# Two output projections of a three-block network: the first three output tiles made together, step by step

## The chip, the cores and the metric

One program on one core of a Trainium2 chip. The time is the device time of one execution in microseconds (us). The engines are TensorE (PE; PEld is its weight load), VectorE (DVE), ScalarE (ACT), GpSimd (POOL) and SyncE (SP), which issues the DMA transfers.

## The reference

Three transformer-like blocks are run one after the other on one sequence of 512 positions and 1024 features in float32. The change touches two matrix products of them, both 1024 x 1024, each followed by a residual addition and an RMS norm:

```python
        # second block
        merged = gates[:, :, 0] * (branches[0] @ branch_proj[l, 0])
        for i in range(1, N_BRANCH):
            merged = merged + gates[:, :, i] * (branches[i] @ branch_proj[l, i])
        h = h + merged @ w_out[l]
        u = rms_norm(h, ffn_norm_g[l])
        gate, val = _split(causal_dwconv(u @ ffn_up[l], ffn_conv_w[l], ffn_conv_b[l]), (D_FF, D_FF))
...
    # third block, end of the forgetting attention
    o = jnp.concatenate(outs, axis=1).reshape(bsz, seq, D_MODEL)
    return o @ w_o
...
        h = h + mix
        hn = rmsnorm(h, ffn_norm_g[i])
        h = h + conv_gated_ffn(hn, ffn_w_gate[i], ffn_w_up[i], ffn_conv_w[i],
                               ffn_conv_b[i], ffn_w_down[i])
```

## The kernel before

Activations lie with features on the 128 partitions and the 512 positions along the free axis. So a 1024-wide product is made of `DT` = 8 output tiles of 128 x 512, each contracted in 8 steps (k = 0 to 7) of 128 features.

**Split operands.** Every float32 operand is kept as two fp32r halves, hi (the rounded value) and lo (the rest). A step of the contraction is three matmuls into the tile's PSUM bank: hi x hi, lo x hi and hi x lo (`Ring.products`, line 363). A tile is 24 matmuls.

**The ring of weights.** All weights pass through one ring (`Ring`, from line 256). A piece is the weights of one output tile, 128 x 1024, 512 KB. SP loads it into one of `RAW` = 2 raw buffers (`load`, line 302); the load of piece s waits until piece s - 2 is parted. ACT rounds it into w_hi (`round`, line 325) in one of `SLOTS` = 3 slots; this waits until the load has landed and until piece s - 3 is used, as that one has the slot. Then w_lo = w_raw - w_hi is made (`rest`, line 331), by POOL in the stage of the second merge, by DVE in the last stage; after that the piece is parted. TensorE waits for "parted" at a piece's first step, and the last matmul of its last step marks it used. The first two pieces of a stage are parted by the stage before, where both know of each other.

**Linear and its order.** `Linear` (line 1498) runs a product. Each tile has one of `BANKS` = 6 PSUM banks in turn. `tensor` issues tile after tile, each with all its steps; with `together` = n above 1, the first n pieces are issued step by step instead: step 0 of each of them, then step 1 of each, and so on, after which the rest follow tile after tile. `fresh` makes the matmuls wait for each operand's tile k at the first use of it. On ACT and DVE the order is one loop over the pieces: the epilogue of tile t, then the rounding (ACT) or the rest (DVE) of the piece three further on.

```python
    def scalar(self, act):
        for s, t, p in self.pieces:
            if s + 1 == self.ends[t]:
                self.act_epilogue(act, t)
            self.flow.ring.round(act, s + Ring.SLOTS)
```

**Residual.** `Residual` (line 1782) is a `Linear` whose epilogue adds the tile to x (DVE, line 1813), makes its hi half (ACT, line 1797) and its square (ACT, line 1806), its lo half (DVE, line 1819) and, from tile 1 on, adds the square to a sum (DVE, line 1827). The sum of all eight goes to a root (`Root`, line 1836), with one matmul after the first piece of the next product.

**The two places.** In `mixer_end` (line 3413, stage s3) `wo2` is the output projection of the second block. Its operand `merged` comes from `mg`, a `MergeLast` (line 3064) just ahead of it on every engine, whose epilogue on DVE takes four operations a tile; the last of them (line 3083) writes merged_lo. In `last_ffn` (line 3534, stage s4) `wo` is the output projection of the forgetting attention; its operand y_fox is written in the stage before, and its first two pieces are parted there. Elsewhere three products already run with `together=3`: `att0` in the first block's end, `f2u` and `low`.

Of the kernel before, what the change touches and what calls it, by code (L numbers as in the profile page):

```python
# [22 lines left out]
DT = D // P  # L23
# [88 lines left out]
class Stage:  # L112


    def __init__(self, nc, name):
        self.nc, self.name, self.stack, self.tiles, self.sems = nc, name, ExitStack(), ExitStack(), []
# [98 lines left out]
class Ctx:  # L215
# [9 lines left out]
    def col(self, name, i=0, n=1):  # L225
        at = COLUMN_AT[name] + i
        return self.column[:, bass.ds(at, n)]
# [1265 lines left out]
def row_pieces(bank, x, source, kt):  # L1493
    return [Piece(bank, x, source[:, k0 * P:min(k0 + DT, kt) * P], min(DT, kt - k0), k0, k0 == 0, k0 + DT >= kt)
            for k0 in range(0, kt, DT)]
# [286 lines left out]
class Residual(Linear):  # L1782


    def __init__(self, flow, name, w_d, src, kt, x, squares, sq, g=None, pair=None, gf=None, squares_f=None, landed=None):
        super().__init__(flow, name, [row_pieces(0, src, w_d[t], kt) for t in range(DT)])
        self.landed = landed
        self.x, self.squares, self.sq, self.g, self.pair, self.gf, self.squares_f = x, squares, sq, g, pair, gf, squares_f
        self.made, self.hid, self.squared, self.summed = (self.sem(n) for n in ("made", "hid", "squared", "summed"))
        self.per = 2 if gf else 1  # L1790
        if pair is not None:
            pair.comes(flow.done, self.first)
# [1620 lines left out]
def mixer_end(c, a, x, xn, y, y_s, part, gates, merged, hidden, w, m, mixed, hidden0, rs, kept, box, forget, following):  # L3413
# [3 lines left out]
    with Stage(nc, "s3") as st:  # L3417
        f = Flow(c, st, on_pool=True)
        y_n, raw2, raw3, raw4, raw5 = y.view(), xn.view(), xn.view(), xn.view(), xn.view()
        col = lambda name, at=0: (lambda k: c.col(name, at + k))  # L3420
# [3 lines left out]
        x_back = [st.sem(f"x_back{k}") for k in range(DT)]  # L3424
        last_gates = Scaled(f, "gt3", a["mg2_w"][6:, 3, :, 0:D], xn, 2, gates[1][:, 2:4, :], tmp=w.pad[:, 2:4, 2:], func=ACT.Sigmoid)
        mg = MergeLast(f, "mg3", a["mg2_w"][:, 3], y_n, 4, [gates[t // 4][:, t % 4, :] for t in range(DT)], part, merged, last_gates)
        wo = Residual(f, "wo2", a["wo2"], merged, DT, x, w.squares, w.sq, col("ffn2_g"), raw2, landed=x_back)
        root2 = Root(f, "rn2", wo, w.squares, rs, DT - 1)
        up = ConvGLU(f, "f3u", a["f3_up"], raw2, hidden, FT, rs, w.pad, w.gate, w.conv,
                     lambda i, t: c.col("ffn2_cw", i * 2 * FT + t), col("ffn2_cb"),  # L3430
# [103 lines left out]
def last_ffn(c, a, x, xn, y, hidden, w, rs, out_d):  # L3534

    nc = c.nc
    with Stage(nc, "s4") as st:
        f = Flow(c, st)
        finished, stored = st.sem("finished"), st.sem("stored")
        raw = xn.view()  # L3540
        wo = Residual(f, "foxo", a["fox_o"], y, DT, x, w.squares, w.sq, lambda k: c.col("ffn3_g", DT + k), raw)
        root = Root(f, "n1", wo, w.squares, rs, DT - 1)
        up = ConvGLU(f, "g1u", a["g1_up"], raw, hidden, 16, rs, w.pad, w.gate, w.conv,
                     lambda i, t: c.col("ffn3_cw", 48 + i * 16 + t), lambda t: c.col("ffn3_cb", 16 + t))
        down = Residual(f, "g1d", a["g1_down"], hidden, 16, x, w.squares, w.sq)
        root_f = Root(f, "fin", down, w.squares, rs, DT - 1)
        c.ring.follow([])
        with nc.Block() as block:  # L3548
            @block.sync
            def _(sp):  # L3550
                c.ring.load_from(sp, c.ring.base)
                for k in range(DT):
                    sp.wait_ge(finished, k + 1)
                    sp.dma_start(out_d[:, k, :], x[:, k, :]).then_inc(stored, 16)
                sp.wait_ge(stored, 16 * DT)

            @block.tensor
            def _(pe):
                wo.tensor(pe)
                up.tensor(pe, {0: root.tensor})  # L3560
                down.tensor(pe)
                root_f.tensor(pe)

            @block.scalar
            def _(act):
                q = InOrder(act, f.achain)
                c.ring.round_first(act)
                wo.scalar(act)
                root.scalar(act, q)
                up.scalar(act)  # L3570
                down.scalar(act)
                root_f.scalar(act, q)

            @block.vector
            def _(dve):
                q = InOrder(dve, f.dchain)
                f.rest_first(dve)
                q(dve.memset(w.pad[:, :, 0:2], 0.0))
                wo.vector(dve, q)
                root.vector(dve)  # L3580
                up.vector(dve, q)
                down.vector(dve, q)
                root_f.vector(dve)
                for k in range(DT):
                    dve.scalar_tensor_tensor(x[:, k, :], x[:, k, :], c.col("fin3_g", k), rs[:, :], ALU.mult,  # L3585
                                             ALU.mult).then_inc(finished, 1)


def build(nc, a, out_d):

    with ExitStack() as keep:
# [14 lines left out]
        with ExitStack() as blocks:  # L3606
# [81 lines left out]
            with ExitStack() as s:  # L3688
                sb("held3", [P, 2 * FT * S], s)
                w = Scratch(lambda n, shape: sb(f"{n}3", shape, s))  # L3690
                mixer_end(c, a, x, xn, y_0, y_s, part, gates, merged, hidden, w, m, mixed, hidden0, rs, kept, box_a, box_a[:, 3, :],
                          [a["fox_w"][1, :, m, :] for m in range(3)] + [a["fox_w"][2, :, 0, :]])
# [3 lines left out]
            with ExitStack() as s:  # L3696
                hidden = pair("hidden41", 2 * DT, s)
                w = Scratch(lambda n, shape: sb(f"{n}4", shape, s))
                last_ffn(c, a, x, xn, y, hidden, w, rs, out_d)
# [144 lines left out]
```

## Time and profile before

| | |
|---|---|
| median of 3 runs | 3968.62 us (3967.27 to 3974.47) |
| the profiled execution | 3969.19 us |
| its span, first to last instruction | 3967.3 us |
| granted TensorE clock, mean of the span | 0.983 |
| PE busy | 96% of the span, 18060 matmuls |
| PEld, DVE, ACT, POOL busy | 78%, 47%, 34%, 26% |
| DMA | 312.42 MB, mean 79 GB/s |

A timeline lists instructions by their start; in square brackets stands how long the engine had been idle before and what ended that, an engine with the tile and line, or a DMA. Starts of matmuls that follow each other at full pace are about 0.23 us apart, though each lasts some 0.39 us, since they are pipelined. w_raw, w_hi and w_lo are the ring's buffers, s_acc the PSUM banks of `Linear`, xn the pair that `Residual` writes, conv and gate the buffers of its squares. PEclk is the granted clock, 1.00 for the 2.4 GHz level and 0.5 for the 1.2 GHz level.

### The profile page before, as it was taken

Reading aid. Unit: us, or ns where it says so; the run is one execution under the profiler, and the core shown is the slowest. Engines: PE = TensorE matmul, PEld = TensorE weight load, DVE = VectorE, ACT = ScalarE, POOL = GpSimd, SP = SyncE. Lnnn points to the kernel's source line nnn. Section 1 sums busy time; section 2 is a strip of 40 time slices with the busy share of each in tenths; the row PEclk is TensorE's granted clock in tenths of the full one; section 3 lists DMA queues with packets and bytes.
Section 4 is the critical chain, followed back from the end, with each engine's and each line's share of the span. In section 5 each row is a group of like instructions: output and inputs, shape, how many; then the busy total and the mean of one; then the engine's idle time right before and its main releaser. Section 6 shows DMA issues by size and latency. Waiting matters only on the chain. (4 is left out here: it accounts for less than half of the span.)

```text
span 3967.3 us, 44735 instructions
## 1 busy us (share of the span) xinstructions
PE 3795.7 (96%) x18060; PEld 3113.0 (78%) x18060; DVE 1849.5 (47%) x2793; ACT 1341.5 (34%) x2165; POOL 1036.4 (26%) x540
## 2 busy tenths in 40 slices
PE   9999989999999989999899998999999999999998
PEld 7887778887788858878777777888788888787886
DVE  3334653334533355555434545774324363333663
ACT  2223553332322243322333333433333333344332
POOL 0000235551000000001435554554344444431000
PEclk9999999999999999999989999999999999999999
DMA  4232112222222320000212223233332233211232
GB/s 151 96 96 80 48 44 74 80 80 80 85 96 95 97 82 27 27 27 18 69 53 70 80 80 98 97 99 96 100 94 86 93 99 98 70 54 53 96 96 85
DMA packets 90077, 312.42 MB, mean 79 GB/s; under 512 B 10384, under 2 KB 11152, under 8 KB 89616
## 3 DMA queue, kind: packets, MB, share of 16 engines
q1 hardware_dynamic: 89872, 309.56, 24.6%
q8 instruction: 144, 2.36, 0.2%
q14 instruction: 61, 0.50, 0.0%
HBM read 305.29 MB, written 4.19 MB: 78 GB/s over the span
## 5 line engine op out<-in xcount | busy, mean ns | idle before, releaser
L331 POOL TENSOR_TENSOR w_lo<-w_raw,w_hi 128x1024 fp32r<-128x1024 f32 (+1 forms) x353 | 854.6, 2422 | 567.3 <-ACT w_hi L325 546.1
L363 PE MATMUL s_acc<-xn_hi,w_hi 128*128 128x512 f32 x1824 | 717.4, 393 | 36.6 <-DVE xn_lo L1778 16.1
L363 PE MATMUL s_acc<-xn_lo,w_hi 128*128 128x512 f32 x1824 | 712.8, 391 | 0.0
L363 PE MATMUL s_acc<-xn_hi,w_lo 128*128 128x512 f32 x1824 | 712.2, 390 | 0.0
L325 ACT ACTIVATE w_hi<-w_raw 128x1024 fp32r<-128x1024 f32 (+2 forms) x421 | 434.0, 1032 | 602.8 <-PE s_acc L363 501.5
L350 POOL CAST w_hi<-w_raw 128x1024 fp32r<-128x1024 f32 (+1 forms) x167 | 176.3, 1056 | 1595.5 <-DVE w_lo L331 877.8
L331 DVE TENSOR_TENSOR w_lo<-w_raw,w_hi 128x1024 fp32r<-128x1024 f32 (+1 forms) x235 | 283.2, 1205 | 362.4 <-ACT w_hi L325 361.6
L363 PEld LDWEIGHTS s_acc<-xn_hi,w_hi 128*128 128x128 f32 x1824 | 344.2, 189 | 113.6 <-DVE xn_lo L1778 17.7
L363 PEld LDWEIGHTS s_acc<-xn_lo,w_hi 128*128 128x128 f32 x1824 | 344.6, 189 | 72.0 <-issue 1.2
L363 PEld LDWEIGHTS s_acc<-xn_hi,w_lo 128*128 128x128 f32 x1824 | 344.2, 189 | 72.1
L363 PE MATMUL s_acc<-hidden_hi,w_hi 128*128 128x512 f32 x784 | 305.0, 389 | 0.0
L363 PE MATMUL s_acc<-hidden_lo,w_hi 128*128 128x512 f32 x784 | 305.0, 389 | 0.0
L363 PE MATMUL s_acc<-hidden_hi,w_lo 128*128 128x512 f32 x784 | 305.0, 389 | 0.0
L363 PE MATMUL rw_b<-xn_hi,w_hi 128*128 128x512 f32 x600 | 250.8, 418 | 2.8 <-DVE part L2399 1.8
L363 PE MATMUL rw_b<-xn_lo,w_hi 128*128 128x512 f32 x600 | 237.0, 395 | 0.0
L363 PE MATMUL rw_b<-xn_hi,w_lo 128*128 128x512 f32 x600 | 236.8, 395 | 0.0
L363 PEld LDWEIGHTS s_acc<-hidden_lo,w_hi 128*128 128x128 f32 x784 | 147.1, 188 | 30.6
L363 PEld LDWEIGHTS s_acc<-hidden_hi,w_hi 128*128 128x128 f32 x784 | 147.1, 188 | 30.5
L363 PEld LDWEIGHTS s_acc<-hidden_hi,w_lo 128*128 128x128 f32 x784 | 147.1, 188 | 30.5
L1813 DVE TENSOR_TENSOR x<-x,s_acc 128x512 f32<-128x512 f32 x48 | 33.0, 687 | 278.8 <-PE s_acc L363 278.8
L363 PE MATMUL hg_b<-xn_hi,w_hi 128*128 128x512 f32 x352 | 143.3, 407 | 12.8 <-ACT gates_h L2386 5.2
L363 PEld LDWEIGHTS rw_b<-xn_hi,w_hi 128*128 128x128 f32 x600 | 115.1, 192 | 32.5 <-issue 6.7
(640 smaller groups left out, 6458.5 us busy)
## 6 DMA issues: line engine op xcount, KB each, us to landing
w_raw<-in_f_up SPq DMA_DIRECT2D x132, 512.0 KB, 3.7
w_raw<-in_mg_w SPq DMA_DIRECT2D x64, 512.0 KB, 3.6
w_raw<-in_g_up SPq DMA_DIRECT2D x64, 512.0 KB, 3.6
w_raw<-in_f_down SPq DMA_DIRECT2D x48, 512.0 KB, 3.5
w_raw<-in_hg_w SPq DMA_DIRECT2D x32, 512.0 KB, 3.9
w_raw<-in_g_down SPq DMA_DIRECT2D x32, 512.0 KB, 3.7
w_raw<-in_fox_w SPq DMA_DIRECT2D x24, 512.0 KB, 3.6
w_raw<-in_f_down SPq DMA_DIRECT2D x24, 384.0 KB, 3.1
```

The lines of the kernel that those rows point to most:

```text
L325: act.activation(hi, raw, ACT.Copy).then_inc(self.rounded, 1)
L331: eng.tensor_tensor(lo, raw, value, ALU.subtract).then_inc(self.parted, 1)
L350: pool.tensor_copy(hi, raw).then_inc(self.rounded, 1)
L363: last = pe.matmul(out, w[:, slot, tile_cols(k)], v[:, k0 + k, :], start=start and k == 0 and n == 0, stop=stop and k == kt - 1 and n == 2)
L1813: made = dve.tensor_tensor(x[:, t, :], x[:, t, :], self.acc(t), ALU.add)
```

## The change

`Residual` takes an argument `together` and hands it to `Linear`; `wo2` and the attention's `wo` are built with `together=3`. So at both places the first three of the eight tiles are issued step by step.

```diff
@@ -1782,8 +1782,9 @@
 class Residual(Linear):
 
 
-    def __init__(self, flow, name, w_d, src, kt, x, squares, sq, g=None, pair=None, gf=None, squares_f=None, landed=None):
-        super().__init__(flow, name, [row_pieces(0, src, w_d[t], kt) for t in range(DT)])
+    def __init__(self, flow, name, w_d, src, kt, x, squares, sq, g=None, pair=None, gf=None, squares_f=None, landed=None,
+                 together=1):
+        super().__init__(flow, name, [row_pieces(0, src, w_d[t], kt) for t in range(DT)], together)
         self.landed = landed
@@ -3424,7 +3425,7 @@
-        wo = Residual(f, "wo2", a["wo2"], merged, DT, x, w.squares, w.sq, col("ffn2_g"), raw2, landed=x_back)
+        wo = Residual(f, "wo2", a["wo2"], merged, DT, x, w.squares, w.sq, col("ffn2_g"), raw2, landed=x_back, together=3)
@@ -3538,7 +3539,7 @@
-        wo = Residual(f, "foxo", a["fox_o"], y, DT, x, w.squares, w.sq, lambda k: c.col("ffn3_g", DT + k), raw)
+        wo = Residual(f, "foxo", a["fox_o"], y, DT, x, w.squares, w.sq, lambda k: c.col("ffn3_g", DT + k), raw, together=3)
```

Only TensorE's order changes; ACT, DVE, POOL and SP keep theirs. TensorE at `wo2` before, the last two steps of tile 0 and the first of tile 1. The semaphore in the waits besides w_parted is the stage's `done`, which counts finished tiles (the program lends its name from an earlier stage):

```order
L363 MATMUL s_acc<-merged_hi,w_hi 128x512 [waits att_exped]
L363 MATMUL s_acc<-merged_lo,w_hi 128x512
L363 MATMUL s_acc<-merged_hi,w_lo 128x512
L363 MATMUL s_acc<-merged_hi,w_hi 128x512 [waits att_exped]
L363 MATMUL s_acc<-merged_lo,w_hi 128x512
L363 MATMUL s_acc<-merged_hi,w_lo 128x512
L363 MATMUL s_acc<-merged_hi,w_hi 128x512 [waits w_parted,att_exped]
L363 MATMUL s_acc<-merged_lo,w_hi 128x512
```

TensorE at `wo2` now, from its first matmul: step 0 of tiles 0, 1 and 2, then step 1 of tile 0:

```order
L363 MATMUL s_acc<-merged_hi,w_hi 128x512 [waits att_exped,w_parted]
L363 MATMUL s_acc<-merged_lo,w_hi 128x512
L363 MATMUL s_acc<-merged_hi,w_lo 128x512
L363 MATMUL s_acc<-merged_hi,w_hi 128x512 [waits w_parted,att_exped]
L363 MATMUL s_acc<-merged_lo,w_hi 128x512
L363 MATMUL s_acc<-merged_hi,w_lo 128x512
L363 MATMUL s_acc<-merged_hi,w_hi 128x512 [waits w_parted,att_exped]
L363 MATMUL s_acc<-merged_lo,w_hi 128x512
L363 MATMUL s_acc<-merged_hi,w_lo 128x512
L363 MATMUL s_acc<-merged_hi,w_hi 128x512 [waits att_exped]
```

The waits for the pieces of tiles 1 and 2 have moved from the 25th and 49th matmul to the 4th and 7th; the one for the operand of step 7 from the 22nd to the 64th.

TensorE in the attention's projection, from the stage's first matmul, now; before, of these rows only the first matmul has a wait, and the next two for w_parted stand at the 25th and the 49th:

```order
L3558 UNCONDITIONAL_BRANCH [waits barrier_Pool_Activation_PE_DVE_SP_release]
L363 MATMUL s_acc<-y_fox_hi,w_hi 128x512 [waits w_parted]
L363 MATMUL s_acc<-y_fox_lo,w_hi 128x512
L363 MATMUL s_acc<-y_fox_hi,w_lo 128x512
L363 MATMUL s_acc<-y_fox_hi,w_hi 128x512 [waits w_parted]
L363 MATMUL s_acc<-y_fox_lo,w_hi 128x512
L363 MATMUL s_acc<-y_fox_hi,w_lo 128x512
L363 MATMUL s_acc<-y_fox_hi,w_hi 128x512 [waits w_parted]
```

Here, too, the second and third piece are asked for at the 4th and the 7th matmul; the wait for the fourth piece stays at the 73rd in both places.

## Rows read from the trace of the kernel before

**Rows 1.** Page, part 1: busy us, share of the span, instructions.

```profile
PE 3795.7 (96%) x18060; PEld 3113.0 (78%) x18060; DVE 1849.5 (47%) x2793; ACT 1341.5 (34%) x2165; POOL 1036.4 (26%) x540
```

**Rows 2.** Timeline of all engines, second merge: start us, us, engine, line, operation, [idle before].

```profile
2431.19 5.70 POOL L331 TENSOR_TENSOR w_lo<-w_raw,w_hi 128x1024 fp32r<-128x1024 f32 x2 [3.60 <-ACT w_hi L325]
...
2434.94 0.40 PE L363 MATMUL s_acc<-merged_hi,w_hi 128*128 128x512 f32 x1
...
2437.65 1.06 ACT L325 ACTIVATE w_hi<-w_raw 128x1024 fp32r<-128x1024 f32 x1 [5.30 <-DMA w_raw<-in_wo]
...
2438.79 2.63 POOL L331 TENSOR_TENSOR w_lo<-w_raw,w_hi 128x1024 fp32r<-128x1024 f32 x1 [1.90 <-ACT w_hi L325]
2438.82 0.39 PE L363 MATMUL s_acc<-merged_hi,w_lo 128*128 128x512 f32 x1
...
2441.73 0.69 DVE L3083 TENSOR_TENSOR merged_lo<-gates_late,merged_hi 128x512 fp32r<-128x512 f32 x1
...
2442.48 0.50 PE L363 MATMUL s_acc<-merged_hi,w_hi 128*128 128x512 f32 x1 [3.27 <-DVE merged_lo L3083]
```

**Rows 3.** The same timeline, end of tile 0 and what follows.

```profile
2443.29 0.39 PE L363 MATMUL s_acc<-merged_hi,w_hi 128*128 128x512 f32 x1
...
2443.49 0.69 DVE L1813 TENSOR_TENSOR x<-x,s_acc 128x512 f32<-128x512 f32 x1 [1.06 <-PE s_acc L363]
...
2444.21 0.72 ACT L1797 ACTIVATE xn_hi<-x,column 128x512 fp32r<-128x512 f32 x1 [5.50 <-DVE x L1813]
...
2444.84 0.61 ACT L1806 ACTIVATE conv<-x 128x512 f32<-128x512 f32 x1
...
2445.36 1.04 ACT L325 ACTIVATE w_hi<-w_raw 128x1024 fp32r<-128x1024 f32 x1
...
2446.47 2.40 POOL L331 TENSOR_TENSOR w_lo<-w_raw,w_hi 128x1024 fp32r<-128x1024 f32 x1 [5.05 <-ACT w_hi L325]
```

**Rows 4.** Timeline of DVE, second merge, additions of tiles 1 and 2.

```profile
2450.56 0.69 DVE L1813 TENSOR_TENSOR x<-x,s_acc 128x512 f32<-128x512 f32 x1 [4.84 <-PE s_acc L363]
...
2456.00 0.69 DVE L1813 TENSOR_TENSOR x<-x,s_acc 128x512 f32<-128x512 f32 x1 [2.61 <-PE s_acc L363]
```

**Rows 5.** Timeline of all engines, attention's projection, start and end of tile 0.

```profile
3645.67 1.23 DVE L331 TENSOR_TENSOR w_lo<-w_raw,w_hi 128x1024 fp32r<-128x1024 f32 x1 [1.45 <-ACT w_hi L325]
...
3646.71 0.63 PE L363 MATMUL s_acc<-y_fox_hi,w_hi 128*128 128x512 f32 x1
...
3651.72 0.39 PE L363 MATMUL s_acc<-y_fox_hi,w_hi 128*128 128x512 f32 x1
...
3651.99 0.69 DVE L1813 TENSOR_TENSOR x<-x,s_acc 128x512 f32<-128x512 f32 x1 [5.07 <-PE s_acc L363]
...
3653.86 1.04 ACT L325 ACTIVATE w_hi<-w_raw 128x1024 fp32r<-128x1024 f32 x1
...
3654.93 1.23 DVE L331 TENSOR_TENSOR w_lo<-w_raw,w_hi 128x1024 fp32r<-128x1024 f32 x1 [0.71 <-ACT w_hi L325]
```

**Rows 6.** Timeline of PE, a group of three tiles elsewhere, and the fourth.

```profile
399.94 0.39 PE L363 MATMUL s_acc<-xn_hi,w_lo 128*128 128x512 f32 x1
401.53 0.47 PE L363 MATMUL s_acc<-xn_hi,w_hi 128*128 128x512 f32 x1 [1.20 <-DVE w_lo L331]
```

**Rows 7.** Timeline of DVE, the same place.

```profile
400.16 1.23 DVE L331 TENSOR_TENSOR w_lo<-w_raw,w_hi 128x1024 fp32r<-128x1024 f32 x1 [0.33 <-ACT w_hi L325]
```

**Rows 8.** Windows: stretch, length, busy us of PE, PEld, DVE, ACT, POOL, PEclk, DMA, GB/s.

```profile
401.50:407.50 6.00, 5.69 (x24) 4.42 (x24) 3.75 (x5) 1.06 (x1) 0.00 (x0) 1.00 0.53 175
...
2412.30:2418.30 6.00, 5.94 (x19) 4.75 (x20) 3.19 (x4) 1.26 (x2) 3.15 (x4) 0.72 0.58 183
...
929.50:935.50 6.00, 5.92 (x15) 4.67 (x16) 0.92 (x2) 0.60 (x2) 0.00 (x0) 0.54 0.21 76
...
2443.60:2447.00 3.40, 3.40 (x10) 2.63 (x9) 1.32 (x2) 2.19 (x3) 0.53 (x1) 0.51 0.19 77
```

**Rows 9.** Timeline of PE, a wait for weights ahead of the second merge.

```profile
2412.36 0.50 PE L363 MATMUL s_acc<-y_hi,w_hi 128*128 128x512 f32 x1 [2.68 <-POOL w_lo L331]
```

## The prediction

> **What bounds the kernel now.** I read the shares of busy time first: TensorE is busy for 96% of the span [rows 1], so the time is TensorE's work plus what it waits. The change adds no matmul and removes none. It can therefore only change how long TensorE waits at the two projections, and how fast TensorE's clock runs there; both are read from timelines of those two places. In the first, the reader is to see which halves of the weights are there when the matmuls ask for them, and one wait for the right operand [rows 2]. Then, from the last matmul of tile 0 on, what has to happen until the weights of tile 3 stand in the slot that tile 0 leaves [rows 3, 5]. The pace of a tile comes from two additions that follow each other [rows 4]: 2456.00 - 2450.56 = 5.44 us for 24 matmuls, 0.227 us each. So a step of three matmuls takes 0.68 us, and the six matmuls that come behind tile 0's last in the new order take 1.36 us. Profile rows say what a matmul's end adds: a tile's addition starts 0.20 us (second merge) and 0.27 us (attention) after the next matmul's start [rows 3, 5].
>
> **Second merge, the first three tiles.** Before, tile 0 issues seven steps, then waits for merged_lo of its last step: the matmul before the wait starts at 2438.82, the one after at 2442.48, which is 3.66 us, or 3.43 more than the pace [rows 2]. In the new order the second step asks for tile 1's halves of the weights, at 2434.94 instead of a whole tile later. GpSimd makes two tiles' w_lo in one unbroken stretch from 2431.19 to 2436.89 [rows 2]; the second is tile 1's. From the end of a w_lo to the matmul I take 0.14 us, from the nearest such wait (401.53 against 400.16 + 1.23) [rows 6, 7]. The wait is then 2436.89 + 0.14 - 2434.94 = 2.09 us. The third step starts asking at 2437.03 + 0.68 = 2437.71, and tile 2's w_lo is ready at 2438.79 + 2.63 = 2441.42, since its load had landed only for a rounding at 2437.65 [rows 2]; none of this stands behind TensorE, so the change doesn't hurry it. That wait is 2441.56 - 2437.71 = 3.85 us. The last operand (2441.73 + 0.69 = 2442.42) is then asked for only some 13 us later and costs nothing. Balance: 2.09 + 3.85 - 3.43 = **+2.5 us**. The wait for the operand is exchanged for a longer one for weights.
>
> **Second merge, tile 3.** A slot of the ring is given back by the last matmul of its tile. Three slots are all held by the three tiles, and come free 0.68 us apart at the very end. ScalarE rounds tile 3's weights only after tile 0's epilogue, as it stands behind it on its queue. From the addition to the end of w_lo it took 2446.47 + 2.40 - 2443.49 = 5.38 us [rows 3]; before, 10.9 us of the two other tiles covered it. Now 1.36 us cover it: 0.20 + 5.38 + 0.14 - 1.36 = **+4.4 us**. Tile 4's halves follow some 2.4 us after tile 3's, one GpSimd pass [rows 3], under the 5.44 us of tile 3, so I expect one such wait and no train of them. Each of tiles 5 to 7 is again refilled under two tiles.
>
> **Attention, tiles 0 to 2.** All operands are there before this stage starts, so nothing is gained. Tile 2's w_lo is made on VectorE until 3645.67 + 1.23 = 3646.90, and the third step would start at 3646.71 [rows 5]: 3646.90 + 0.14 - 3646.71 = **+0.3 us**.
>
> **Attention, tile 3.** The same refill, with VectorE's shorter w_lo: 3654.93 + 1.23 - 3651.99 = 4.17 us, so 0.27 + 4.17 + 0.14 - 1.36 = **+3.2 us** [rows 5]. Tile 4 needs about the same again on the same two engines, 4.2 us from tile 1's addition, which starts when tile 3's w_lo ends; with 5.44 us of tile 3 before it, some 1.2 us remain, so I take nothing. The kernel already has one group of three tiles with a fourth behind it: at 401.53 TensorE had waited 1.20 us for w_lo there [rows 6], with no epilogue ahead of the rounding. That wait is the rule of the sum, 1.36 us subtracted included.
>
> **The clock.** The wait for merged_lo was followed by a stretch at a granted clock of 0.51, the 1.2 GHz level [rows 8]. Tile 1 took 2450.56 - 2443.49 = 7.07 us for that, 1.63 more than tile 2 [rows 3, 4]. The wait of 2.68 us for a w_lo [rows 9] was followed by six microseconds at 0.72; the 1.20 us wait by 1.00 [rows 8]. The new waits at either tile 3 are above 2.68, so I charge **+1.6 us at each**, and at the second merge's start 1.6 before and 1.6 after. The bounds are nothing at all, as after 1.20 us, and 2.8 us, as in the six microseconds at 0.54 ((1 - 0.54) x 6) [rows 8]. The Trainium skill, "TensorE: Matmul & The Clock Gate", section "Loop structure matters more than you think", says that a nest that runs all contraction steps of one output tile back to back keeps the array's clock up, and one that waits before a tile's matmuls lets it fall. By that rule the sum is 13.7; were the clock to hold everywhere, 8.8.
>
> **Sum.** Second merge 2.5 + 4.4 + 1.6 = 8.5; attention 0.3 + 3.2 + 1.6 = 5.1 (5.2 unrounded); together **+13.7 us**. The profiled execution took 3969.19 us (span 3967.3), so 3982.9. It lies 0.57 us above the median of the runs shown (3968.62), against which I give 3982.3, 0.34% slower. A measurement of this kernel can tell about 0.2%, 7.9 us, from no change: the bound is 3976.6. Both places end ahead of a root that needs all eight tiles, and then TensorE goes on with the next product; I see nothing later that would give the time back.
>
> **Rivals.**
> *The clock holds.* The drop after tile 3's waits doesn't come, and the one that was there goes with the operand's wait: 13.7 - 1.6 - 1.6 - 1.6 = 8.8, so 3977.4. For it: the 1.20 us wait lost nothing. Against it: 2.68 us did.
> *Not slower: the refill is covered.* Place: the wait ahead of tile 3. If tile 3's halves were ready when tile 2 ends, the price there, 4.4 + 1.6 and 3.2 + 1.6, falls away, and 13.7 - 10.9 = 2.8 us stay: 3971.4, no change that can be told. It decides at 1.36 us: the refill must not take longer than the six matmuls. Speaking for it: between tiles 1 and 7 no wait for a refill shows before. Against it: 5.7 and 4.6 us by the rows, and the wait of 1.20 us of a shorter one. The Trainium skill, "Perfetto Trace Analysis", section "Optimizing Tensor Performance", advises turning independent groups through different PSUM banks, so that reading out one overlaps the next group's matmuls; by it these three banks' epilogues would be covered and the time would be this rival's. The trace agrees for tiles that end 5.44 us apart [rows 4]; no row shows it for three that end together.
> *Longer.* The clock stays low longer at the three waits (2.8 instead of 1.6 each, +3.5), and GpSimd needs 2.85 us for a w_lo (5.70 for two [rows 2]) instead of 2.40: 13.7 + 3.5 + 0.45 = 17.6, so 3986.2.
> *Faster.* All that the change can take away is the operand's wait with its clock, 3.43 + 1.63 = 5.1 us, 0.13%. Even with every new wait at zero this is within 0.2%.
>
> **How the numbers follow.** The forecast gets 0.66, the longer case 0.14, the holding clock 0.12 (it lies 0.8 us above the bound, so I count half of it as slower), the covered refill 0.07, anything faster 0.01. Slower is 0.66 + 0.14 + 0.06 = 0.86, same 0.06 + 0.07 = 0.13, faster 0.01. The range goes from 3976.0, under the holding clock, to 3986.5, over the longer case; it leaves out the covered refill, and what measurement and mixtures add.
>
> **What would show it.** In the profile after: at the second merge no wait for merged_lo, and two for GpSimd's w_lo of about 2 and 3.8 us at the second and third step; then, after 72 matmuls, one of about 4.2 us for w_lo ahead of tile 3. In the attention's projection one of about 3.1 us for VectorE's w_lo at the same place. Behind each of the long ones matmuls at 0.42 us for some 3 us. Tiles 4 to 7 run without waits. The forecast is wrong if tile 3 starts within a microsecond of tile 2's last matmul, if tile 4 waits too, or if weights of tile 2 at the second merge are there before 2441.

## The result and the profile after

The changed kernel takes 3981.95 us (median of 8 runs, 3979.60 to 3988.92). Beside it, on the same chip, the kernel before took 3971.44 us (8 runs, 3967.27 to 3974.47). The ratio is 1.0028, 95% interval 1.0017 to 1.0038: slower by 7 to 15 us. The profiled execution took 3981.35 us with a span of 3979.5.

First the two stretches as wholes, from a product's first matmul to the first of the next product, in the windows view (stretch, length, busy us of PE, PEld, DVE, ACT and POOL, PEclk, DMA share, GB/s). Before, the second merge's projection and the attention's:

```profile
2434.10:2483.00 48.90, 45.56 (x193) 37.20 (x193) 21.83 (x27) 16.43 (x22) 21.97 (x9) 0.97 0.30 97
...
3644.50:3689.80 45.30, 45.25 (x193) 37.27 (x193) 23.50 (x29) 16.43 (x22) 0.00 (x0) 0.96 0.27 83
```

And after:

```profile
2432.20:2488.80 56.60, 48.11 (x193) 38.57 (x192) 27.16 (x31) 16.38 (x22) 22.39 (x9) 0.91 0.26 83
...
3650.90:3701.10 50.20, 47.14 (x193) 38.02 (x194) 23.24 (x29) 16.44 (x22) 0.00 (x0) 0.93 0.23 75
```

The first is 7.7 us longer, the second 4.9: 12.6 us, where the spans differ by 12.2. The same 192 matmuls take more time in both, at a lower mean clock. What TensorE waited for at the merge stands in its timeline after, which answers to [rows 2]:

```profile
2435.12 0.47 PE L363 MATMUL s_acc<-merged_hi,w_hi 128*128 128x512 f32 x1 [2.05 <-POOL w_lo L331]
...
2438.34 0.77 PE L363 MATMUL s_acc<-merged_hi,w_hi 128*128 128x512 f32 x1 [2.27 <-POOL w_lo L331]
...
2455.41 0.39 PE L363 MATMUL s_acc<-merged_hi,w_lo 128*128 128x512 f32 x1
2459.97 0.55 PE L363 MATMUL s_acc<-merged_hi,w_hi 128*128 128x512 f32 x1 [4.17 <-POOL w_lo L331]
```

The wait for merged_lo is gone. The 4th and the 7th matmul wait for GpSimd's second halves of tiles 1 and 2. The 73rd, tile 3's first, starts 4.56 us after the one before it, 4.33 more than the pace of 0.23. Here is what happens in that time, all engines, after, which answers to [rows 3]:

```profile
2454.48 0.69 DVE L1814 TENSOR_TENSOR x<-x,s_acc 128x512 f32<-128x512 f32 x1 [12.04 <-PE s_acc L363]
...
2455.20 0.72 ACT L1798 ACTIVATE xn_hi<-x,column 128x512 fp32r<-128x512 f32 x1 [19.82 <-DVE x L1814]
...
2455.83 0.61 ACT L1807 ACTIVATE conv<-x 128x512 f32<-128x512 f32 x1
...
2456.35 1.04 ACT L325 ACTIVATE w_hi<-w_raw 128x1024 fp32r<-128x1024 f32 x1
...
2457.47 5.13 POOL L331 TENSOR_TENSOR w_lo<-w_raw,w_hi 128x1024 fp32r<-128x1024 f32 x2 [19.28 <-ACT w_hi L325]
...
2459.97 0.55 PE L363 MATMUL s_acc<-merged_hi,w_hi 128*128 128x512 f32 x1 [4.17 <-POOL w_lo L331]
```

It is the chain of before, operation by operation, from the addition over first half, square and rounding to GpSimd's second half. Nothing in it is slower. Only the 10.9 us of matmuls that lay over it are now 1.36. GpSimd had been idle for 19.28 us before it: the ring had stood still, full, while three tiles ran. At the attention the same, after, which answers to [rows 5]:

```profile
3668.08 0.69 DVE L1814 TENSOR_TENSOR x<-x,s_acc 128x512 f32<-128x512 f32 x1 [14.72 <-PE s_acc L363]
...
3669.95 1.04 ACT L325 ACTIVATE w_hi<-w_raw 128x1024 fp32r<-128x1024 f32 x1
3671.02 1.23 DVE L331 TENSOR_TENSOR w_lo<-w_raw,w_hi 128x1024 fp32r<-128x1024 f32 x1 [0.72 <-ACT w_hi L325]
...
3672.30 0.80 PE L363 MATMUL s_acc<-y_fox_hi,w_hi 128*128 128x512 f32 x1 [2.98 <-DVE w_lo L331]
```

The clock behind the waits, after, in windows:

```profile
2438.30:2443.20 4.90, 4.87 (x12) 3.88 (x13) 3.96 (x7) 0.00 (x0) 0.00 (x0) 0.51 0.32 107
2443.20:2455.40 12.20, 12.20 (x55) 10.10 (x54) 0.69 (x1) 0.20 (x1) 0.00 (x0) 1.00 0.00 0
2460.00:2463.70 3.70, 3.70 (x10) 2.88 (x11) 3.70 (x3) 0.00 (x0) 2.59 (x1) 0.54 0.55 151
...
3672.30:3675.40 3.10, 3.10 (x7) 2.48 (x8) 2.20 (x4) 2.19 (x3) 0.00 (x0) 0.51 0.53 169
```

Behind all three, TensorE ran at the 1.2 GHz level for 3.1 to 4.9 us. The second window lies within the three tiles: matmuls into three banks in turn run at the 2.4 GHz level and 0.23 us apart, as tile after tile does. The order itself costs nothing.

### The profile page after: what moved, and what is told of

Same layout as the page of the kernel before. It is cut to its first block and busy times, and to the rows that moved or that the text cites. A ratio compares the mean times of both kernels' runs of the same rounds, so it can differ in the third digit from the quotient of the medians.

```text
span 3979.5 us, 44735 instructions
## 1 busy us (share of the span) xinstructions
PE 3801.8 (96%) x18060; PEld 3118.4 (78%) x18060; DVE 1850.6 (47%) x2793; ACT 1343.6 (34%) x2165; POOL 1035.8 (26%) x540
```

## Experiments

Three theories. **Refill**, the prediction's: the loss is the wait for tile 3's weights at either place, with the clock behind it. **Order**: accumulating in three banks in turn is slower as such. **Start**: the second and third piece are asked for too early. The windows above speak against order already. All ratios are to runs of the kernel before on the same chip.

**The merge alone.** The attention's `together=3` is taken out.

> Only the second merge's projection keeps three tiles together; the attention's is issued tile after tile again. Refill theory (the loss is the wait for tile 3's weights at either place, with the drop of the clock behind it): the merge keeps a wait of 4.3 us ahead of tile 3 and slow matmuls behind it, the attention shows no wait before tile 3, and the time is 5 us below the change's and 6 us above before. Rival, order (three accumulations in turn run at a slower pace): each place loses in proportion to its interleaved matmuls, so half of 11 us stays, 5.5 us, with no wait needed for it. Rival, start (the loss is that the second and third piece are asked for too early): all of the loss is at the merge, where the waits of 2.2 and 2.5 us stand, and the time stays at the change's.

Measured: 3977.64 us, ratio 1.0016 (1.0007 to 1.0026). The merge's product took 56.5 us from its first matmul to the next product's, and the attention's 45.21, with no wait ahead of tile 3. The wait at the merge is the change's:

```profile
2461.18 0.60 PE L363 MATMUL s_acc<-merged_hi,w_hi 128*128 128x512 f32 x1 [4.16 <-POOL w_lo L331]
```

The refill theory's split holds. Start is out as the whole cause, since some 4 us went with the attention.

**The attention alone.** The merge's `together=3` is taken out.

> Only the attention's projection keeps three tiles together. Refill theory: a wait of 3.1 us ahead of tile 3 of the attention's projection, some 8 matmuls at the half clock behind it, and 5 us above before. Order: 5.5 us above before, spread over the 72 matmuls. Start: the early asks cost 0.1 to 0.3 us in this place, so no more than that above before.

Measured: 3976.99 us, ratio 1.0015 (1.0006 to 1.0024); the attention's product took 49.88 us against 45.25 before. Two rows of the timeline at the merge, in before's order, and the attention's tile 3:

```profile
2442.71 0.77 PE L363 MATMUL s_acc<-merged_hi,w_hi 128*128 128x512 f32 x1 [3.19 <-DVE merged_lo L3084]
...
2445.22 0.80 PE L363 MATMUL s_acc<-merged_hi,w_hi 128*128 128x512 f32 x1 [0.89 <-DVE merged_lo L3084]
...
3668.65 0.79 PE L363 MATMUL s_acc<-y_fox_hi,w_hi 128*128 128x512 f32 x1 [2.97 <-DVE w_lo L331]
```

The early asks cost next to nothing here, and still 4.6 us are lost: start is out at this place. The first two rows show something else. In before's own order the merge's operand was late twice here (the product took 50.89 us, not 48.83). The size of that stall varies from one execution to the next.

**Half of the steps together.** Steps 0 to 3 of the three tiles in turn, then each tile's other four.

```diff
-            for k in range(head[0][2].kt):
+            some = head[0][2].kt if self.name not in ("wo2", "foxo") else 4
+            for k in range(some):
                 for s, t, p in head:
                     piece(s, t, p, [k])
+            if some < head[0][2].kt:
+                for s, t, p in head:
+                    piece(s, t, p, range(some, p.kt))
```

> Three tiles together for steps 0 to 3 only, at both places; then steps 4 to 7 of tile 0, of tile 1, of tile 2. The second and third piece are asked for as early as in the change, but tile 0 ends 5.4 us before tile 2. Refill theory: 24 matmuls behind tile 0's last cover the chain of 5.7 or 4.6 us but for 0.2 to 0.3 us, so no wait above 0.5 us ahead of tile 3 at either place, no slow matmuls there, and a time 10 us below the change's, within 3 us of before. Order: half of the interleaved matmuls, so half of the loss, 5.5 us above before. Start: the same time as the change's.

Measured: 3973.42 us, ratio 1.0009 (1.0000 to 1.0018), 8.5 us below the change. The attention's product is back at 45.24 us with no wait. At the merge 50.95 us, and ahead of tile 3 only this:

```profile
2462.87 0.47 PE L363 MATMUL s_acc<-merged_hi,w_hi 128*128 128x512 f32 x1 [0.15 <-POOL w_lo L331]
```

The early asks stood as in the change (2.27 - 0.23 and 2.66 - 0.23 us over the pace at the 4th and 7th matmul). So what is left of the merge's loss, 2.1 us over before, is theirs with the clock behind them, less the operand's wait, and 0.3 us ahead of tile 3. The large part went with the cover alone: no engine did less work.

**The refill ahead of the epilogue.** For tile 0's slot, ScalarE's rounding is issued ahead of tile 0's epilogue, and at the attention VectorE's making of the second half, too (at the merge GpSimd makes it, and has no epilogue).

```diff
+    def scalar(self, act):
+        if self.together == 1:
+            return super().scalar(act)
+        head = self.pieces[:self.together]
+        self.flow.ring.round(act, head[0][0] + Ring.SLOTS)
+        for s, t, p in self.pieces:
+            self.act_epilogue(act, t)
+            if t:
+                self.flow.ring.round(act, s + Ring.SLOTS)
```

and `vector` alike, with `dve_epilogue` and with `self.flow.rest` in place of the rounding.

> Three tiles together at both places, but ScalarE rounds tile 3's weights, and VectorE or GpSimd makes their second half, ahead of tile 0's epilogue instead of behind it. Refill theory: the addition, the first half and the square (0.69 + 0.72 + 0.62 us, 1.9 us to the start of the rounding) leave the chain, so the wait ahead of tile 3 falls from 4.3 to about 2.5 us at the merge and from 3.1 to about 1.3 us at the attention, the latter with no drop of the clock behind it: about 5 us below the change's time. Order and start: the wait's length plays no part, and the time is the change's.

Measured: 3978.05 us, ratio 1.0016 (1.0007 to 1.0026), 3.9 us below the change, where some 5 were expected. The waits ahead of tile 3, and, new, ahead of tile 4 (two rows for the merge, two for the attention):

```profile
2461.78 0.47 PE L363 MATMUL s_acc<-merged_hi,w_hi 128*128 128x512 f32 x1 [2.37 <-POOL w_lo L331]
2467.63 0.47 PE L363 MATMUL s_acc<-merged_hi,w_hi 128*128 128x512 f32 x1 [0.16 <-POOL w_lo L331]
...
3670.54 0.50 PE L363 MATMUL s_acc<-y_fox_hi,w_hi 128*128 128x512 f32 x1 [1.18 <-DVE w_lo L331]
3676.77 0.50 PE L363 MATMUL s_acc<-y_fox_hi,w_hi 128*128 128x512 f32 x1 [0.50 <-DVE w_lo L331]
```

Over the pace that is 2.52 and 1.34 us ahead of tile 3, against 2.5 and 1.3 expected. Neither was followed by a slow clock:

```profile
2461.70:2465.10 3.40, 3.31 (x15) 2.79 (x16) 2.61 (x5) 2.19 (x3) 0.01 (x1) 1.00 0.51 154
3670.50:3673.90 3.40, 3.36 (x15) 2.79 (x16) 1.93 (x3) 1.89 (x4) 0.00 (x0) 1.00 0.51 154
```

**The chain one operation longer.** The change, with tile 0's square made twice.

```diff
             else:
+                if self.together == 3:
+                    act.activation(self.sq[:, 1, :], self.x[:, t, :], ACT.Square)
                 out = out[:, :]
```

> The change, with tile 0's square made twice on ScalarE (once into a buffer that is overwritten later), so that the rounding of tile 3's weights starts one operation later at both places; squares start 0.52 us ahead of what follows them. Refill theory: the wait ahead of tile 3 grows by 0.5 us at either place, from 4.3 to 4.85 and from 3.1 to 3.65 us over the pace. Order and start: it stays as it was. The time of one look can't tell 1 us.

Measured: 3989.14 us in a single run. The 73rd matmul starts 5.08 us after the 72nd at the merge and 3.88 at the attention, which is 4.85 and 3.65 over the pace, both as expected to the hundredth.

```profile
2464.74 0.77 PE L363 MATMUL s_acc<-merged_hi,w_hi 128*128 128x512 f32 x1 [4.69 <-POOL w_lo L331]
...
3679.62 0.79 PE L363 MATMUL s_acc<-y_fox_hi,w_hi 128*128 128x512 f32 x1 [3.49 <-DVE w_lo L331]
```

Taking operations out of the chain shortened the wait by their time, and putting one in lengthened it by its time. The chain is the cause of the wait.

**Two tiles, six steps.** At the merge steps 0 to 5 of tile 0, then of tile 1, then the last two of either, with `together=2`; the attention as before.

```diff
+            if self.name == "wo2":
+                for ks in (range(6), range(6, DT)):
+                    for s, t, p in head:
+                        piece(s, t, p, ks)
...
```

> At the merge alone: steps 0 to 5 of tile 0, steps 0 to 5 of tile 1, steps 6 and 7 of tile 0, steps 6 and 7 of tile 1, then tile after tile; the attention tile after tile as before. Refill theory: the second piece is asked for 4.1 us after the first, not 0.7, the third only after 48 matmuls, the last operand 8.2 us after the start instead of 4.8, and tile 3 has 6.8 us of matmuls between tile 0's end and its own start against a chain of 5.7. So no wait above 1 us anywhere in the 192 matmuls, no slow ones, 44 to 45 us for the product where before took 48.8, and a time 4 to 5 us below before, about 0.1%. Order: 36 matmuls are taken out of their turn, so 2 us above before. Start: the second piece is still asked for before tile 0 is done, so the same as before or a little above.

Measured: 3966.05 us, ratio 0.9987 (0.9978 to 0.9996), 5.9 us below before. The merge's product took 44.91 us, with no slow matmul and one wait; it is for the operand of step 7, not for weights, and at 1.10 us idle a little above the 1 us expected:

```profile
2443.86 0.50 PE L363 MATMUL s_acc<-merged_hi,w_hi 128*128 128x512 f32 x1 [1.10 <-DVE merged_lo L3088]
```

**Two tiles together.** The change with `together=2` at both places, and at the merge alone.

> The change with two tiles together instead of three, at both places; the third slot of the ring then holds tile 2's weights while the pair runs. Refill theory: at the merge one wait of 1.2 to 2.2 us for the second piece at the fourth matmul, none for an operand, none ahead of tile 2, and ahead of tile 3 none above 0.3 us (5.44 + 0.68 us of matmuls against a chain of 5.7); 45 to 47 us for the product. At the attention 45.2 us as before. The time is 0 to 3 us below before. Order: 96 instead of 144 interleaved matmuls, so 7 us above before. Start: the fourth matmul still waits, so a third to a half of the change's loss, 4 to 5 us above before.

Measured: 3962.44 us, ratio 0.9977 (0.9965 to 0.9988); the merge's product 45.07 us, the attention's 45.23. The merge as a whole, and its one wait:

```profile
2430.50:2475.60 45.10, 43.80 (x194) 35.99 (x193) 27.63 (x29) 16.50 (x22) 22.11 (x9) 1.00 0.34 105
```

```profile
2432.73 0.47 PE L363 MATMUL s_acc<-merged_hi,w_hi 128*128 128x512 f32 x1 [1.30 <-POOL w_lo L331]
```

PEclk is 1.00 over all of it. The product's gain is 48.83 - 45.07 = 3.8 us; the time fell by more than that, and more than the 0 to 3 us expected.

At the merge alone, with the attention tile after tile:

> Two tiles together at the second merge alone, the attention's projection tile after tile as before. Refill theory: the pair's gain was all at the merge, so as in the run with two tiles at both places: 45 us for the merge's product, no slow matmuls, one wait of 1 to 2.3 us for the second piece; the attention 45.2 us. By that the time is 4 us below before, 3967 to 3969, and what lay beyond 4 us in the run with two tiles at both places was spread of the executions. Rival: two tiles together give something at the attention, too, or after it; then this kernel is 4 to 5 us slower than the one with two tiles at both places, and the attention's product there must be the shorter one.

Measured: 3967.75 us, ratio 0.9995 (0.9986 to 1.0004), products 44.69 and 45.18 us. The attention's product is the same with and without the pair, so the 5 us between the two medians have no place there. Both were run once more, beside each other:

> Two tiles together at both places, the same kernel as before under a new name, beside the one with two tiles at the merge alone on the same chip. The products took 45.07 and 45.23 us here, 44.69 and 45.18 us there, so nothing in either place tells the two apart. Refill theory: both at the same time within 2 us, some 4 us below before, and the 5 us between their first medians were spread. Rival, the pair gives something at the attention: 5 us between them again.

> Two tiles together at the merge alone, again. Refill theory: within 2 us of the kernel with two tiles at both places. Rival: 5 us above it.

Measured: 3966.67 us, ratio 0.9992 (0.9983 to 1.0000), and 3964.66 us, ratio 0.9992 (0.9983 to 1.0000). The two agree, so I put the first difference down to spread. Two tiles at the merge are worth some 4 us against before by the timelines, 0.1%, which the timings show at the edge of what they can tell, and about 15 us against the change.

## Why the prediction was right

The sum was 13.7 us against the profiled execution; the two products lengthened by 7.8 and 4.8 us (56.64 - 48.83 and 50.08 - 45.25, matmul start to matmul start), 12.6 together. The medians differ by 10.5. Term by term, over the pace:

| term | predicted | profile after |
|---|---|---|
| merge, waits of tiles 1 and 2 | 2.09 + 3.85 | 2.20 + 2.45 |
| merge, operand's wait taken away | 3.43 | 3.43 |
| merge, clock at the start, after less before | 0 | 0.7 |
| merge, wait ahead of tile 3 | 4.4 | 4.33 |
| merge, clock behind it | 1.6 | 1.7 |
| attention, tile 2's piece | 0.3 | 0.1 |
| attention, wait ahead of tile 3 | 3.2 | 3.13 |
| attention, clock behind it | 1.6 | 1.5 |

The clock's rows are worked out from the windows: length times (1 - PEclk), 3.70 x 0.46 and 3.10 x 0.49, and at the merge's start 4.90 x 0.49 = 2.4 against 3.40 x 0.49 = 1.7 before [rows 8].

**What held.** "A slot of the ring is given back by the last matmul of its tile", and three of them come free at the very end: both waits came at their place and within 0.1 us of their size, and two experiments moved them by the size of what was taken out or put in. One wait and no train of them, too: tile 4 did not wait. The clock fell behind each long wait. So the rival that the clock holds is out, and so is the one that the refill is covered; half of the steps together shows what would have been needed for the latter, 5.4 us of matmuls behind tile 0's last instead of 1.36. The rule that a nest which waits ahead of a tile's matmuls lets the clock fall (the Trainium skill, "TensorE: Matmul & The Clock Gate", section "Loop structure matters more than you think") agrees with the windows: 0.51 to 0.54 behind three waits. It did not come true behind every wait: with the refill ahead of the epilogue, waits of 2.37 and 1.18 us left the clock at 1.00. The advice to turn through PSUM banks (the Trainium skill, "Perfetto Trace Analysis", section "Optimizing Tensor Performance") was met here with three banks, and still the reading out was not covered: it mattered how far apart the groups end, and which weights wait behind the epilogue.

**What was mis-sized.** The wait for tile 2's piece at the merge, "3.85 us", was 2.45. I took it from the one execution of before, and said that nothing in it stands behind TensorE. That is so, but the wait hangs on when the loads land. In the execution of before, tile 0's own weights were late: the load let ScalarE round them only at 2430.05, and the product's first matmul, at 2434.17, stood 1.26 us behind the last one of `mg`, 1.03 more than the pace. The profile names no releaser for it; by half of GpSimd's stretch of 5.70 us [rows 2] tile 0's w_lo ended about 2434.04, an estimate. Before:

```profile
2430.05 1.06 ACT L325 ACTIVATE w_hi<-w_raw 128x1024 fp32r<-128x1024 f32 x1 [4.18 <-DMA w_raw<-in_wo]
...
2434.17 0.47 PE L363 MATMUL s_acc<-merged_hi,w_hi 128*128 128x512 f32 x1 [0.87 <-issue]
```

After, tile 0's weights were rounded at 2427.36, and the first matmul had no wait. The last row is tile 2's w_lo:

```profile
2427.36 1.06 ACT L325 ACTIVATE w_hi<-w_raw 128x1024 fp32r<-128x1024 f32 x1 [1.21 <-DMA w_raw<-in_wo]
...
2428.50 2.39 POOL L331 TENSOR_TENSOR w_lo<-w_raw,w_hi 128x1024 fp32r<-128x1024 f32 x1 [0.99 <-ACT w_hi L325]
...
2432.24 0.39 PE L363 MATMUL s_acc<-merged_hi,w_hi 128*128 128x512 f32 x1
...
2435.46 2.73 POOL L331 TENSOR_TENSOR w_lo<-w_raw,w_hi 128x1024 fp32r<-128x1024 f32 x1 [0.48 <-ACT w_hi L325]
```

Tile 2's load waits until tile 0's piece is parted, which is when tile 0's w_lo ends. That was 1.35 us ahead of the first matmul after (2430.89), and by the estimate 0.13 us ahead of it before. So tile 2's w_lo was ready 5.95 us behind the first matmul after (2438.19), and 7.25 us behind it before (2441.42). "Weights of tile 2 at the second merge are there before 2441" was named as a sign that the forecast is wrong, and it came true. It strikes this term, and not the waits ahead of tile 3, which hang on other rows.

The load of tile 2 has a spread of its own, too. With three tiles together the 7th matmul waited 2.45, 2.44 (the merge alone), 2.43 (half of the steps), 3.31 (refill first) and 4.96 us (square twice) over the pace. In the last, ScalarE stood for 4.69 us until the load of tile 2 had landed:

```profile
2439.58 1.06 ACT L325 ACTIVATE w_hi<-w_raw 128x1024 fp32r<-128x1024 f32 x1 [4.69 <-DMA w_raw<-in_wo]
```

The range had no bound for this. The operand's wait that the change takes away varies as well: in before's order it was 3.43 us in one execution, and 3.35 with a second one of 0.89 us idle behind it in the run with the attention alone. So the waits at the start of the merge, a loss of 2.5 us by the sum, are a loss of 1.2 by these two profiles (2.20 + 2.45 - 3.43), and would come out otherwise with others. The clock at the merge's start made up for part of it: I had put 1.6 us before and 1.6 after, and it was 1.7 and 2.4. The forecast rested on tile 3 and stood for that reason. Added unrounded, its terms give 13.6 us, not 13.7; the 8.8 us of the holding clock follow from that, as 13.7 less three times 1.6 would be 8.9.

A part of the match is luck: the 3982.3 us were given against a median of 3968.62 from 3 runs. The runs beside the change have 3971.44. The difference of 10.5 us is below the 13.7 given, while the time itself is met to 0.4 us.

## What to carry to other kernels

Working through several output tiles step by step hides a late operand, but it holds one weight slot for each of them until the end, and gives all back at once; keep one slot fewer in the group than the ring has, or end the tiles far enough apart to cover the whole refill. Count into the refill everything that stands ahead of the rounding on its queue, here a tile's epilogue. Before asking for more tiles in turn, look when the weights of the last of them are ready: a late operand can be exchanged for later weights.

## What the runs showed that I had not expected

Some of VectorE's operations last until GpSimd has finished a w_lo. After, at the merge, on VectorE:

```profile
2432.80 2.46 DVE L3083 CAST merged_hi<-gates_late 128x512 fp32r<-128x512 f32 x1
...
2435.90 0.68 DVE L3081 TENSOR_TENSOR gates_late<-gates_late,s_acc 128x512 f32<-128x512 f32 x1
...
2438.77 0.43 DVE L3083 CAST merged_hi<-gates_late 128x512 fp32r<-128x512 f32 x1
...
2458.10 2.27 DVE L1820 SCALAR_TENSOR_TENSOR xn_lo<-x,column,xn_hi 128x512 fp32r<-128x512 f32 x1 [0.79 <-ACT xn_hi L1798]
2460.29 2.85 DVE L1828 TENSOR_TENSOR conv<-conv,gate 128x512 f32<-128x512 f32 x1
```

and on GpSimd:

```profile
2432.18 2.80 POOL L331 TENSOR_TENSOR w_lo<-w_raw,w_hi 128x1024 fp32r<-128x1024 f32 x1 [1.29 <-ACT w_hi L325]
```

The same cast took 2.46 us and 0.43 us. The long one began within GpSimd's operation and ended 0.3 us after it (2435.26 against 2434.98). xn_lo took 2.27 and the squares' sum 2.85 us, beside the two w_lo that began at 2457.47, and 0.75 and 0.68 us at 2464.53 and 2465.20, where none ran. Not every operation is held up: the operation at 2435.90 reads a PSUM bank, lies within the w_lo from 2435.46 to 2438.19, and took 0.68 us. At the attention, where VectorE makes w_lo itself, none of this shows. The Trainium skill, "SBUF — State Buffer", section "SBUF: two separate sides", says that GpSimd shares a pair of ports with those VectorE operations that read two inputs from SBUF or run in a mode with two ports, and that whichever starts first holds the pair for its whole instruction. The rows agree. Which operation meets which w_lo differs from one execution to the next, and merged_lo stands behind these casts. That this is why the operand's wait at the merge varies is argued from these rows; no run tried it.

Also, the wait of 2.37 us with the refill ahead of the epilogue was followed by the full clock, the one of 2.68 us [rows 9] by a mean of 0.72 over six microseconds [rows 8], and the one of 2.27 us at the merge's start after, 0.9 us behind one of 2.05, by 0.51. So the length of a single wait does not put these rows in order.
